# Head 0 of the expert layer routed in fewer steps, with gathers and dots beside the last product, a norm vector spread by TensorE, and idle turns at the start

**Profiler page.** One profiled execution on the slowest core, in us unless ns is written; L12 is line 12 of the kernel. 1 busy time (PEld: TensorE's weight loads), 2 busy tenths in 40 slices (PEclk: granted clock), 3 DMA queues, 4 the chain that ended last, 5 costly groups with the idle time before them and its releaser, 6 DMA issues.

```text
span 2113.7 us, 17053 instructions
## 1 busy us (share of the span) xinstructions
PE 1355.9 (64%) x5019; PEld 889.1 (42%) x5019; DVE 1564.4 (74%) x2057; ACT 557.3 (26%) x948; POOL 896.9 (42%) x539
## 2 busy tenths in 40 slices
PE   8999999999999999245416416416426326326326
PEld 6888888888877888112102102102102102102102
DVE  5666655566545565899888888888987988988976
ACT  6545444454533453111101101101101101101102
POOL 2000000000000002676686685686686686686670
PEclk9999999999999999677668668668668668668668
DMA  8665444455553558999999999999999999999998
GB/s 274 197 182 183 155 145 147 139 177 181 179 175 105 188 171 309 423 422 421 422 422 422 422 422 422 422 422 422 422 422 422 422 422 422 422 422 422 422 422 340
DMA packets 148970, 684.19 MB, mean 324 GB/s; under 512 B 12888, under 2 KB 15280, under 8 KB 82864
## 3 DMA queue, kind: packets, MB, share of 16 engines
q0 software_dynamic: 73728, 536.90, 61.1%
q1 hardware_dynamic: 74304, 144.20, 21.5%
q10 hardware_dynamic: 880, 2.32, 0.3%
HBM read 681.28 MB, written 2.10 MB: 323 GB/s over the span
## 4 chain that ended last, share of the span: by engine, by line
PE 40%; DMA 28%; DVE 18%; POOL 7%; issue 6%; DVEq 0%; ACT 0%; POOLq 0%; SPq 0%; ACTq 0%
DMA arena<-in_expert_u_dram,expert_id 24%; PE bank L1258 11%; PE bank L1260 11%; PE bank L1259 11%; DVE h L1196 8%; POOL arena L511 7%; DMA arena<-in_expert_v_dram,expert_id 3%; DVE arena L1175 3%; PE bank L1363 1%; DVE arena L1090 1%; DVE arena L1086 1%; DVE arena L1089 1%; PE bank L1370 1%; DVE arena L1087 1%; PE bank L1381 1%
## 5 line engine op out<-in xcount | busy, mean ns | idle before, releaser
L1447 PE MATMUL bank<-arena 128*128 128x512 f32 x1024 | 513.8, 645 | 737.8 <-ACT arena L780 680.6
L511 POOL DMA_INDIRECT arena<-in_expert_u_dram,expert_id x256 | 359.5, 1404 | 1044.7 <-issue 849.6
L1447 PEld LDWEIGHTS bank<-arena 128*128 128x128 f32 x1024 | 195.7, 203 | 1055.3 <-ACT arena L780 540.8
L1175 DVE CUSTOM_DVE_ANT_0 arena<-arena 128x2048 f32<-128x2048 f32 x256 | 583.7, 2291 | 39.0 <-DMA arena<-in_expert_u_dram,expert_id 36.3
L511 POOL DMA_INDIRECT arena<-in_expert_v_dram,expert_id x256 | 521.8, 2038 | 90.4 <-issue 76.2
L860 DVE TENSOR_TENSOR w_lo<-arena,w_hi 128x1024 fp32r<-128x1024 f32 (+1 forms) x266 | 322.8, 1214 | 317.8 <-ACT w_hi L566 316.7
L1196 DVE SCALAR_TENSOR_TENSOR h<-arena,h 128x1024 f32 (+1 forms) x256 | 328.8, 1284 | 119.7 <-DMA arena<-in_expert_v_dram,expert_id 106.8
L566 ACT CAST w_hi<-arena 128x1024 fp32r<-128x1024 f32 (+1 forms) x266 | 275.8, 1037 | 324.8 <-PE bank L1260 306.4
L1258 PE MATMUL bank<-w_hi,xt_a_hi 128*128 128x512 f32 (+1 forms) x768 | 306.3, 399 | 0.0
L1260 PE MATMUL bank<-w_hi,xt_a_lo 128*128 128x512 f32 (+1 forms) x768 | 298.3, 388 | 0.0
L1259 PE MATMUL bank<-w_lo,xt_a_hi 128*128 128x512 f32 (+1 forms) x768 | 297.5, 387 | 0.0
(11 more groups left out here) (189 smaller groups left out, 937.2 us busy)
## 6 DMA issues: line engine op xcount, KB each, us to landing
arena<-in_w_in_dram SPq DMA_DIRECT2D x56, 512.0 KB, 4.3
arena<-in_w_cv_dram SPq DMA_DIRECT2D x32, 512.0 KB, 3.8
arena<-in_w_ck_dram SPq DMA_DIRECT2D x32, 512.0 KB, 3.7
arena<-in_w_out_dram SPq DMA_DIRECT2D x32, 512.0 KB, 4.0
arena<-in_w_cq_dram SPq DMA_DIRECT2D x32, 512.0 KB, 3.8
arena<-in_w_co_dram SPq DMA_DIRECT2D x32, 512.0 KB, 3.9
arena<-in_w_pq_dram SPq DMA_DIRECT2D x32, 512.0 KB, 4.3
arena<-in_expert_u_dram,expert_id POOLq DMA_INDIRECT x256, 33.9
```

The source lines that it names most:

```text
L511: pool.indirect_dma_start(out=expert_rows[:, SLOTS[k], :], out_offset=None, in_=table[:, :], in_offset=bass.IndirectOffsetOnAxis(ap=expert ...
L1175: dve.tensor_tensor_reduce(expert_rows[:, SLOTS[k], :], expert_rows[:, SLOTS[k], :], mt_rows[:, 0, :], 1.0, 0.0, ALU.mult, ALU.add, act_in ...
L1447: ins = pe.matmul(bank[CHUNKS * t + c][:, :], diag[:, k % DIAGS, :], expert_rows[:, SLOTS[k], c * NCH:(c + 1) * NCH], start=(first and k = ...
```

**Timings so far.**

| | before |
|---|---|
| time, median of 3 runs | 2115.67 us (2114.35 to 2116.3) |
| profiled execution | 2115.91 us |
| its span | 2113.7 us |
| TensorE busy, share of the span | 64% |
| VectorE busy | 74% |
| ScalarE busy | 26% |
| GpSimd busy | 42% |
| DMA, all queues | 684.19 MB, mean 324 GB/s |
| of it the gathers (software queue) | 536.90 MB, 61.1% of the 16 engines' span |

**Reference program.**

```python
# h = x; attention (two head groups), cross attention over 256 memory tokens, then:
def peer(xn, w_pq, sub_keys1, sub_keys2, expert_u, expert_v):   # xn = rms_norm(h, g_ffn)
    q = (xt @ w_pq).reshape(T, PEER_HEADS, 2, PEER_DKEY // 2)   # 256 tokens, 8 heads
    s1 = jnp.einsum('thd,nd->thn', q[:, :, 0], sub_keys1)       # 128 keys each
    s2 = jnp.einsum('thd,nd->thn', q[:, :, 1], sub_keys2)
    v1, i1 = lax.top_k(s1, 16)
    v2, i2 = lax.top_k(s2, 16)
    cand = v1[..., :, None] + v2[..., None, :]                  # 256 candidates
    cidx = i1[..., :, None] * 128 + i2[..., None, :]
    top_s, pos = lax.top_k(cand, 16)
    eidx = jnp.take_along_axis(cidx, pos, axis=-1)              # 16 of 16384 experts
    gate = jax.nn.softmax(top_s, axis=-1)
    u = expert_u[e_c]                                           # rows of 2048
    a = jnp.einsum('td,thkd->thk', x_c, u)
    w = g_c * jax.nn.gelu(a, approximate=False)
    return jnp.einsum('thk,thkd->td', w, expert_v[e_c])
# out = rms_norm(h + peer(...), g_final)
```

**Change tried.**

- Routing of head 0 takes three places beside the last product's second chunk instead of five: both halves at (1, 3), candidates and best at (1, 4), ids at (1, 5).
- Eight gathers of head 0 (six `u`, then two `v`) are held to the counts 16, 16, 18, 20, 22, 24, 26, 27 of used units of the last product, instead of six `u` at 12, 15, 18, 21, 24, 27. The other `u` gathers wait for the same buffers as before, and `v` gathers 2 to 15 follow.
- VectorE does five dots of head 0 beside the last product.
- `g_final` is no longer loaded as a broadcast of 128 rows (1 MB) by SyncE; it goes as 16 rows with the other gains, and TensorE transposes its columns, broadcast, into four banks, from which ScalarE copies it.
- 19 transposes whose result isn't used stand on TensorE before the first product.
- Sub-keys and gains are loaded from GpSimd's queue once unit 2 is split, instead of from ScalarE's.

```diff
--- before.py
+++ after.py
@@ -50,7 +50,7 @@
 NEG = -1e30
 LEAST = -3.0e38
-G_ATTN, G_MEM, G_QA, G_KVA, G_MIX, G_CROSS, G_FFN, G_ROWS = 0, 16, 32, 36, 38, 54, 70, 86
+G_ATTN, G_MEM, G_QA, G_KVA, G_MIX, G_CROSS, G_FFN, G_FINAL, G_ROWS = 0, 16, 32, 36, 38, 54, 70, 86, 102
 N_X, N_MEM, N_C, N_MIX, N_H1, N_H2, N_OUT, N_COLS = 0, 2, 4, 8, 12, 14, 16, 19
 NORMS = (N_X, N_MEM, N_C, N_MIX, N_H1, N_H2, N_OUT, N_OUT + 1)
@@ -151,6 +151,7 @@
              **{(n, 3): [("h2", 2 * n - 2), ("h2", 2 * n - 1)] for n in (1, 2, 3)}}
 BESIDE_PQ = {(0, 4): [("h2", 6), ("h2", 7)],
              **{(n, j + (n > 1)): [(kind, 2 * n - 2), (kind, 2 * n - 1)] for n in (1, 2, 3) for j, kind in ((1, "rq"), (2, "rs"))}}
+DOTS_BESIDE = {(2, 6): 0, (3, 1): 1, (3, 5): 2, (3, 6): 3, (3, 7): 4}
 AFTER_PQ = [("rq", 6), ("rq", 7), ("rs", 6), ("rs", 7)]
...
...
@@ -439,10 +443,8 @@
             sp.wait_ge(turned, FIRST_STEP)
             sp.dma_start(gain_wide, bcast(g_ffn, P)).then_inc(gain_landed, 16)
             pairs(L_co)
-            pairs(L_pq)
-
-            sp.wait_ge(residual, 2)
-            sp.dma_start(final_gain, bcast(g_final, P)).then_inc(gain_landed, 16)
+            pair(L_pq, 0)
+            pair(L_pq, 1)
             for n in range(2 * T):
                 t, a = n // 2, n % 2 * D // 2
                 sp.wait_ge(normed, n + 1)
@@ -463,11 +465,16 @@
                 pool.affine_select(out=mask[:, b * P:(b + 1) * P], in_=mask[:, b * P:(b + 1) * P],
                                    compare_op=ALU.is_ge, fill=NEG, base=0, pattern=[[-1, P]],
                                    channel_multiplier=1).then_inc(made_consts, 1)
+            pool.wait_ge(split_lo, 3)
+            pool.dma_start(key_rows[:, 0, :], sub_keys1).then_inc(keys_landed, 16)
+            pool.dma_start(key_rows[:, 1, :], sub_keys2).then_inc(keys_landed, 16)
+            load_gains(pool, ((G_MEM, g_mem), (G_QA, g_q_a), (G_KVA, g_kv_a), (G_MIX, g_mla_o), (G_MIX + 8, g_moba_o),
+                              (G_CROSS, g_cross), (G_FFN, g_ffn), (G_FINAL, g_final)), gains_landed)
             pool.iota(counts[:, :], pattern=[[1, TOPK]], base=0, channel_multiplier=0,
                       allow_small_or_imprecise_dtypes=True).then_inc(made_consts, 1)
-            pool.wait_ge(small_landed, 16 * 4)
+            pool.wait_ge(small_landed, 16 * 2)
             group_out(pool, STEP_G["consts", 0])
             a0, a1, a2 = ang
             pos_b = pos_t[:, :].unsqueeze(2).to_broadcast((P, T, FREQS))
@@ -483,6 +490,7 @@
             EARLY = 6
+            BESIDE_LAST = (16, 16, 18, 20, 22, 24, 26, 27)
             first_waits = {
                 6: (split_lo, UNITS - 2),
                 7: (weights_used, UNITS - 4),
@@ -491,29 +499,41 @@
                 12: (weights_used, UNITS)}
             assert UNITS % RING == 2
+            def row(k, table, parity):
+                pool.indirect_dma_start(
+                    out=expert_rows[:, SLOTS[k], :], out_offset=None, in_=table[:, :],
+                    in_offset=bass.IndirectOffsetOnAxis(ap=expert_id[:, parity * TOPK + k:parity * TOPK + k + 1], axis=0),
+                ).then_inc(rows_landed[k], 16)
+
+            def first_gather():
+
+                hold(pool, routed, 1, passed)
+                for n, units in enumerate(BESIDE_LAST):
+                    hold(pool, weights_used, L_pq.u0 + units, passed)
+                    if n >= EARLY:
+                        hold(pool, dotted, n - EARLY + 1, passed)
+                    row(n % EARLY, expert_v if n >= EARLY else expert_u, 0)
+                for k in range(EARLY, TOPK):
+                    if k in first_waits:
+                        semaphore, value = first_waits[k]
+                        hold(pool, semaphore, value, passed)
+                    row(k, expert_u, 0)
+                for k in range(len(BESIDE_LAST) - EARLY, TOPK):
+                    hold(pool, dotted, k + 1, passed)
+                    row(k, expert_v, 0)
+
             def gather(head, i, parity):
-
-                for v, table in enumerate((expert_u, expert_v)):
-                    if v == 0:
-                        hold(pool, routed, head + 1, passed)
-                    for k in range(TOPK):
-                        if v:
-                            hold(pool, dotted, head * TOPK + k + 1, passed)
-                        elif not isinstance(head, int) or head:
-                            pool.wait_ge(combined, (head - 1) * TOPK + k + 1)
-                            hold(pool, added, (head - 1) * TOPK + k + 1, passed)
-                        elif k < EARLY:
-                            hold(pool, weights_used, L_pq.u0 + PER_CHUNK + LEAD + 1 + LEAD * k, passed)
-                        elif k in first_waits:
-                            semaphore, value = first_waits[k]
-                            hold(pool, semaphore, value, passed)
-                        pool.indirect_dma_start(
-                            out=expert_rows[:, SLOTS[k], :], out_offset=None, in_=table[:, :],
-                            in_offset=bass.IndirectOffsetOnAxis(ap=expert_id[:, parity * TOPK + k:parity * TOPK + k + 1], axis=0),
-                        ).then_inc(rows_landed[k], 16)
-
-            gather(0, 0, 0)
+                hold(pool, routed, head + 1, passed)
+                for k in range(TOPK):
+                    pool.wait_ge(combined, (head - 1) * TOPK + k + 1)
+                    hold(pool, added, (head - 1) * TOPK + k + 1, passed)
+                    row(k, expert_u, parity)
+                for k in range(TOPK):
+                    hold(pool, dotted, head * TOPK + k + 1, passed)
+                    row(k, expert_v, parity)
+
+            first_gather()
             gather(1, 0, 1)
             with pool.Fori(1, ROUTER_HEADS * T // 2) as i:
                 gather(2 * i, i, 0)
@@ -528,8 +548,6 @@
             act.copy(nmx[:, 0:1], ident[:, 0:1])
             act.dma_start(pos_i[:, :], positions.rearrange("(t p) -> t p", p=P)).then_inc(small_landed, 16)
             act.dma_start(freq[:, :], bcast(freqs, P)).then_inc(small_landed, 16)
-            act.dma_start(key_rows[:, 0, :], sub_keys1).then_inc(small_landed, 16)
-            act.dma_start(key_rows[:, 1, :], sub_keys2).then_inc(small_landed, 16)
             def root_of(at, n):
@@ -661,8 +679,6 @@
             for u in range(2):
                 step("x", u)
                 split(u)
-            load_gains(act, ((G_MEM, g_mem), (G_QA, g_q_a), (G_KVA, g_kv_a), (G_MIX, g_mla_o), (G_MIX + 8, g_moba_o),
-                             (G_CROSS, g_cross), (G_FFN, g_ffn)), gains_landed)
             split(2)
             def load_mem():
@@ -783,6 +799,10 @@
             gates(0)
             groups_out(act, n_groups)
             stage(1)
+            act.wait_ge(gain_spread, 1)
+            for c in range(CHUNKS):
+                ins = act.copy(final_gain[:, c * NCH:(c + 1) * NCH], bank[SPREAD_BANKS[c]][:, :])
+            ins.then_inc(final_gain_ready, 1)
             def one_head(head):
                 gelu(head)
@@ -995,7 +1015,7 @@
                 step("x", u)
                 split(u)
             split(2)
-            dve.wait_ge(small_landed, 16 * 4)
+            dve.wait_ge(small_landed, 16 * 2)
             dve.tensor_copy(pos_f[:, :], pos_i[:, :]).then_inc(pos_ready, 1)
             q_heads = q_rows.rearrange("p t (h n) -> p t h n", h=HEADS)
@@ -1151,12 +1171,19 @@
                                                   scalar=rstd[:, N_H2 + t:N_H2 + t + 1],
                                                   in1=gain_wide, op0=ALU.mult, op1=ALU.mult))
+            def dot(head, k):
+
+                dve.wait_ge(rows_landed[k], 32 * head + 16)
+                dve.tensor_tensor_reduce(expert_rows[:, SLOTS[k], :], expert_rows[:, SLOTS[k], :], mt_rows[:, 0, :], 1.0, 0.0,
+                                         ALU.mult, ALU.add, act_in[:, k:k + 1]).then_inc(dotted, 1)
+
             dve.wait_ge(made_consts, 3)
             dve.wait_ge(gain_landed, 16)
             product(L_pq, BESIDE_PQ, norm=N_H2, others={
                 (0, 7): lambda: norm_of(N_H2, [(T, D)]), (1, 0): lambda: token_rows(0), (1, 1): lambda: token_rows(1),
-                (1, 3): lambda: (own.wait(), route_half(0, 0)), (1, 4): lambda: route_half(0, 1),
-                (1, 5): lambda: route_cands(0), (1, 6): lambda: route_best(0), (1, 7): lambda: route_ids(0)})
+                (1, 3): lambda: (own.wait(), route_half(0, 0), route_half(0, 1)),
+                (1, 4): lambda: (route_cands(0), route_best(0)), (1, 5): lambda: route_ids(0),
+                **{at: lambda k=k: dot(0, k) for at, k in DOTS_BESIDE.items()}})
             for kind, j in AFTER_PQ:
                 step(kind, j)
@@ -1170,10 +1197,8 @@
             def dots(head):
-                for k in range(TOPK):
-                    dve.wait_ge(rows_landed[k], 32 * head + 16)
-                    dve.tensor_tensor_reduce(expert_rows[:, SLOTS[k], :], expert_rows[:, SLOTS[k], :], mt_rows[:, 0, :], 1.0, 0.0,
```

(25 more changed lines are left out.)

**After the run.** Run time stayed within half a per cent, down by 0.15%.

The changed kernel takes 2112.52 us (median of 20 runs, 2110.77 to 2113.91) against 2115.62 us for the kernel before (20 runs, 2114.35 to 2116.57): 3.1 us less, ratio 0.9985, 95% interval 0.9979 to 0.9991. That lies in the forecast's range, and it is less than half of the 6.6 us that were forecast.

The account below looks back on a forecast made before the run. The prediction took TensorE to bound the kernel up to about 849 us and full DMA engines from there to 2103 us. Its terms, 2.1 + 2.5 + 2 = 6.6 us, gave 2109.0 us, between 2105.0 and 2112.8.

Parts of the forecast that it names:

- What bounds the kernel: Whole kernel: TensorE sets the pace to about 849 us, then 16 full DMA engines at 422 GB/s to 2103 us.
- The vector's load: Final norm vector's 1 MB load among the gathers falls away: 2.5 us of full DMA engines at 422 GB/s saved.
- The start: First unit's matmuls: idle turns bring the faster clock by about 10.6 us; eleven matmuls, 0.19 us less each, give 2.1 us.
- the feed of the second unit: Behind the first unit: the next unit's split ended at 13.8 us, which just allows the 2.1 us gain.
- Head 0's part: Routing at 803.5 us: ids about 2.8 us sooner; with denser gather pacing about 2 us more transfer before engines fill.
- The way to the other side: Last product: paced gathers delay weights, VectorE waits in a dot, DMA runs dry; 10 us lost, 2119 us; slower 0.05.
- The sum: Whole kernel: 2.1 + 2.5 + 2 = 6.6 us less, from 2115.7 to 2109 us; chance of faster 0.77.

**Why the prediction was half right.**

The forecast was 6.6 us: 2.1 us for the start (idle transposes that bring TensorE's faster clock to the first matmuls), 2.5 us for the 1 MB load of the final norm vector that falls away, and 2 us for the experts of head 0, which are known and gathered earlier. Measured were 3.1 us, 2112.52 us against 2115.62 us.

The main cause of the measured 3.1 us is the part of head 0: shorter routing and the gathers, two of `expert_v` among them, that go beside the last product. Put into the kernel before alone it took 2112.91 us against 2115.51 us, 2.6 us less. Removing the 1 MB load of the final norm vector, for which the largest gain was forecast, gave only 0.65 us alone and 0.7 us as the last part added, neither of them clear of zero.

- **What bounds the kernel.** The step was that TensorE sets the pace to about 849 us and the 16 DMA engines, at 422 GB/s, the time from there to 2103 us. That held, and more strictly than was said: in seven kernels the MB moved between 788 and 988 us (with 1.05 MB added where the vector is never loaded) gave the begin of the last row of expert work to within 0.7 us, while the end of the last product, between 848.1 and 852.1 us, did not go with it.
- **The vector's load, forecast at 2.5 us.** This is the step that failed. It took the engines for full where the load stood ("nearly full from 810 us on"), so that 1 MB less is 2.5 us less. They passed 409, 377 and 348 GB/s in the three stretches of 10 us from 810 us, not 422, and in the last of them a part of that was the load itself. GpSimd can't issue the next gathers until TensorE frees ring slots; in the kernel before, the load, issued at 830.3 us, passed in that wait. With it taken out of the kernel before alone, the two stretches of 4 us from 832 us passed 181 and 309 GB/s instead of 377 and 379, 1.06 MB less, and the engines stood at 0 GB/s for 0.8 us. In the changed kernel they fell to 102 GB/s after 842 us, behind a gather that had waited 5.80 us for TensorE. The same load put back at 829.9 us took 2113.18 us, 0.7 us more than the changed kernel; put where the engines have no gap, at 1025.7 us, 2114.73 us, 2.2 us more. So 2.5 us was about the price of 1 MB in a full stretch, charged at a place where it wasn't full. The Trainium skill ("DMA: Bandwidth & Descriptors", section "Terms") has the descriptors of the software path, which the gathers take here (the queue "software_dynamic" on the page of the profile), written to rings. That such a ring passes nothing when nobody refills it is a reading of this, and the 0 GB/s agree: no gather was issued in the 8 us before 834.3 us.
- **The start, forecast at 2.1 us.** The mechanism held, the size did not. After 19 idle transposes the first matmuls of 512 columns take 0.39 us and follow each other every 0.23 us, instead of 0.63 and 0.42 us. The profile's granted clock reads 1.00 there in both kernels and doesn't mark the difference. But where it reads 0.50 in the changed kernel (the level of 1.2 GHz, from 836 to 838.6 us), such a matmul took 0.60 us and the next began 0.43 us after it, so the slow start is the lower level by its spacing. The second unit began 2.8 us sooner (13.20 against 15.96 us). The Trainium skill ("TensorE: Matmul & The Clock Gate", section "What's actually happening") has activity release the throttle; the spacing in this trace agrees. Then TensorE met the next limit: the weights of the fourth unit landed at 14.8 us, VectorE split them ahead of the low part of the tokens that TensorE needed, and TensorE waited 1.33 us. The third unit was 1.2 us ahead, the first chunk of the last product too (773.34 against 774.50 us). With the start alone put into the kernel before (with it the later loads of sub-keys and gains) the kernel took 2114.71 us, 0.8 us less, with an interval that holds zero. The prediction checked the feed of the second unit, and not that of the third.
- **Head 0's part, forecast at 2 us.** This held: 2.6 us alone. The ids of head 0's experts, forecast 2.8 us sooner, came 3.1 us sooner with this part alone (800.26 against 803.34 us) and 4.1 us sooner together with the start (799.21 us); there the 10 us from 800 us passed 286 GB/s instead of 151. No run separates the shorter routing from the pacing of the gathers and the dots.
- **The way to the other side.** The prediction feared that VectorE waits in a dot with other work behind it. It didn't wait for a row, but the dot of 2.3 us itself stood ahead of a split and of a copy that TensorE needed; TensorE stalled for 1.84 us, and the last product ended at 852.05 us. With that dot moved away, and one early gather less, the product ended at 848.30 us and the kernel took 2113.60 us, 1.1 us more than the changed kernel. So a removed stall gave nothing in the median. What it costs by itself stays open: the edit took an early gather away with it, the runs of the two kernels overlap, and the one trace without the stall is of the fastest execution, with 0.8 MB more passed by 988 us than in the changed kernel's. That the lost early gather is what cost the 1.1 us is argued, not shown.
- **The sum.** Alone, the three parts gave 0.8, 0.65 and 2.6 us, 4.05 us in all, and together 3.1 us. The start and head 0 together (the changed kernel with the vector loaded at 829.9 us) gave 2.3 us, less than head 0 alone. The medians are good to half a us to one us (an estimate from the spread of the runs), so whether the start still adds anything beside the other parts stays open. How deep the gap between 840 and 856 us is differs from one execution to the next. The changed kernel and the one with the vector loaded at 1025.7 us are the same up to there and issue their gathers at the same times to 0.1 us up to 835 us; they pass 293 and 392 GB/s in the 4 us from 840 us. The traces show one reason: behind the same stall TensorE's granted clock was 0.67 from 836 to 840 us in the first and 1.00 in the second, and the next gather was issued at 841.94 and at 840.23 us. What makes the clock fall in one and not in the other stays open.

**What to carry to other kernels.**

A transfer taken away is worth its bytes only in a stretch where the engines still have work queued without it: look at who issues next and what that issue waits for, not at the busy share with the transfer in it. Where a later part runs at the full DMA rate, count the MB moved by its begin; in one execution that number says what the changes ahead of it are worth, and engines that are late beside it cost only what they keep from being transferred. A wait filled in front of the first matmul is worth what the second and third unit let through, so follow the feed of three units, not of one.

**What the runs showed of the hardware that was not expected.**

- After TensorE had stood for 1.84 us in the changed kernel its granted clock was 0.67 in the next full stretch of 4 us, and in that 0.50, the level of 1.2 GHz, from 836 to 838.6 us. The instructions behind the wait show it:

```profile
834.71 3.28 PE L1414 MATMUL bank<-keys_T,arena 128*128 128x128 f32 x16 [1.84 <-issue]
837.64 0.77 PE L1283 MATMUL bank<-w_hi,xt_a_hi 128*128 128x512 f32 x1
838.21 0.60 PE L1284 MATMUL bank<-w_lo,xt_a_hi 128*128 128x512 f32 x1
838.64 0.41 PE L1285 MATMUL bank<-w_hi,xt_a_lo 128*128 128x512 f32 x1
```

  Sixteen matmuls of the same form took 2.02 us at 808.15 us. In the kernel with the vector loaded again at 829.9 us the clock stayed at 1.00 in these stretches, though TensorE was busy for only 2.18 of the 4 us from 832 us, and so it did with the load at 1025.7 us (2.16 us) and with head 0's part alone (2.01 us). Of four traces with such a stall, one shows the lower level behind it.
- Steady gathers of 1 MB passed 422 GB/s. The Trainium skill ("DMA: Bandwidth & Descriptors", section "Measured (HBM→SBUF, 128 partitions, SWDGE, issued from GpSimd)") has 341 GB/s for one transfer of 1 MB and 425 GB/s for one of 16 MB; this trace lies at the second with transfers of the size of the first. A gather landed 33.9 us after its issue (median) and one passed every 2.49 us, so by an estimate from these two some 14 were under way at once; that this is the reason is not shown.
